# GLA writes the first MLP's normalized input, sample work moves one slot ahead, and weights and tables get other room

## What was changed

GLA itself computes the RMSNorm with `g_pre_mlp` for every row tile once its residual is done (`hm_square` on ACT, `hm_rstd` on GpSimd, `hm_scale` on DVE) and stores bf16 rows `xh`. Tiles 5 and on are taken from the residual buffer; tiles 0 to 4 are loaded again from `xa` in slots 8 to 12. MLP 0 loads `xh` into the room of `facc` and transposes straight from there; it has no norm of its own ahead of the up-projections. The sample step of group t+1 runs in slot t, the sample rows' output comes before that of tile 15, and the first two weight blocks of each kind of MLP 0 are loaded during the last GLA slots, in the room of GLA projection weights that are no longer needed. The S5 tables alternate between two buffers. The `ident` tile stays in place for all phases.

```diff
 TILES = SEQ // 128
+
+SPOS = TILES - 1
+
+def pos(t):
+
+    return t if t < SPOS else TILES
+
+def tile_at(p):
+
+    return p if p < SPOS else ("S" if p == SPOS else TILES - 1)
+
+def rows_at(p):
+    return 64 if p == SPOS else 128
+
+HM_FIRST = 5
+
+def hm_slot(t):
+
+    return ([t - 2] if t >= HM_FIRST + 2 else []) + ([t - HM_FIRST - 3] if HM_FIRST + 3 <= t < 2 * HM_FIRST + 3 else [])
+
+HM_ORDER = [p for t in range(TILES) for p in hm_slot(t)] + [14, 15, 16]
+HM = {p: k for k, p in enumerate(HM_ORDER)}
+
+def hm_done(p):
+    return 17 + HM[p] + 1
...
-        for t in range(TILES):
-            nxt = self.vr(t + 1) if t + 1 < TILES else []
-            order += nxt + [("U", t, p) for p in range(2)]
-            order += [("sI", t), ("sU", t, 0), ("sU", t, 1)] + gla_slot_front(t)
+        order += self.sample(0)
+        for t in range(TILES - 1):
+            order += self.vr(t + 1) + [("U", t, p) for p in range(2)]
+            order += self.sample(t + 1) + gla_slot_front(t)
             order += [("op", t - 1)] if t > 0 else []
-        order += [("op", 15), ("op", 16)]
+        order += [("op", 14), ("U", 15, 0), ("U", 15, 1), ("op", 15), ("op", 16)]
         for use in order:
...
     m = Mem()
-    with region(nc, "g") as (sb, ps):
-        m.ident = sb("ident", [128, 128], BF16)
-        m.win = sb("win", [128, 8, GIN], BF16)
-        m.wout = sb("wout", [128, 8, D], BF16)
+    free = [[BASE, AT["ident"]], [AT["ident"] + 256, AT["wu0"]], [AT["hn0"], TOP]]
+
+    def at(n, shape, dt, offset):
+        return nc.alloc_sbuf_tensor_at(f"{n}_g", shape, dt, offset=offset)
+
+    def sb(n, shape, dt):
+        size = -(-math.prod(shape[1:]) * (2 if dt == BF16 else 4) // 32) * 32
+        part = next(x for x in free if x[1] - x[0] >= size)
+        part[0] += size
+        return at(n, shape, dt, part[0] - size)
+
+    with region(nc, "g") as (_, ps):
+        m.ident = at("ident", [128, 128], BF16, AT["ident"])
+        m.wqk, m.wv = at("wqk", [128, 8, 1024], BF16, AT["wu0"]), at("wv", [128, 8, 1024], BF16, AT["wd0"])
+        m.wr, m.wout = sb("wr", [128, 8, 1024], BF16), sb("wout", [128, 8, D], BF16)
+        m.wgl = sb("wgl", [128, 8, 16], BF16)
...
     for t in range(TILES):
-        if t > 0:
-            store_S0(t - 1)
-        if t + 1 < NB:
-            load_S0(t + 1)
+        store_S0(t)
+        if t + 2 < NB:
+            load_S0(t + 2)
         if t >= 2:
             store_x(t - 2)
         if t > 0:
+            for p in hm_slot(t - 1):
+                store_hm(p)
+        if 1 <= t <= 6:
...
+        if t >= 8:
+            load_xr(t - 1)
         if t + 12 <= TILES:
             load_x(t + 12)
         if t == 6:
-            sp.wait_ge(s.hn, 16)
+            sp.wait_ge(s.hn, 17)
+            sp.dma_start(out=m.gpre[:], in_=bc_rows(T["g_pre_mlp"][0:1, :])).then_inc(s.gate_in, 16)
+        if t + 1 in range(HM_FIRST + 3, 2 * HM_FIRST + 3):
+            load_again(t - HM_FIRST - 2)
+        if t == 13:
+            sp.wait_ge(s.ring_dve, RING.emptied(("q", 3, 3)))
             sp.dma_start(out=m.identf, in_=T["ident_f"]).then_inc(s.const2_in, 16)
+            load_xr(15)
+            load_xr(16)
+    sp.wait_ge(s.Tfin, 4)
+    sp.dma_start(out=T["glap"].rearrange("h k v -> k h v"), in_=m.T[:, :, :]).then_inc(s.S0_out[0], 16)
     store_x(14)
-    load_xr(16)
-    store_S0(15)
-    sp.wait_ge(s.Tfin, 4)
-    sp.dma_start(out=T["glap"].rearrange("h k v -> k h v"), in_=m.T[:, :, :]).then_inc(s.S_out, 16)
+    store_hm(13)
+    store_hm(14)
     store_x(15)
+    store_hm(15)
     store_x(16)
-    sp.wait_ge(s.S0_out[0], 16 * 8)
+    store_hm(16)
+    sp.wait_ge(s.S0_out[0], 16 * 9)
     sp.wait_ge(s.S0_out[1], 16 * 8)
-    sp.wait_ge(s.S_out, 16)
     for i in range(2):
         sp.wait_ge(s.xr_out[i], 16 * (9 - i))
+        sp.wait_ge(s.hm_out[i], 16 * (9 - i))
     bar.close(sp, 1)
...
+    def o_sample():
+        pe.wait_ge(s.og, SPOS)
+        pe.wait_ge(s.ring_dve, RING.emptied(("sI", 15)))
+        pe.wait_ge(s.const2_in, 16 * 6)
+        for h in range(H):
+            pe.matmul(m.po[0:64, h, :], lhsT=m.attS[:, h, :], rhs=m.vS[:, h * DV:(h + 1) * DV], start=True, stop=False)
+            for hv in range(2):
+                ins = pe.matmul(m.po[0:64, h, hv * 128:(hv + 1) * 128], lhsT=m.oTs[:, 2 * h + hv, :], rhs=m.identf, start=False, stop=(hv == 1))
+        ins.then_inc(s.o_full, 1)
...
-    for t in range(TILES):
-        if t + 1 < TILES:
-            vr("v", t + 1)
+    sample(0)
+    for t in range(TILES - 1):
+        vr("v", t + 1)
         attention(t)
         k_trans(t)
-        if t + 1 < TILES:
-            vr("r", t + 1)
+        vr("r", t + 1)
         o_tile(t)
         if t > 0:
             o_trans(t - 1)
-        sample(t)
+        sample(t + 1)
         if t + 10 <= TILES:
             hn_trans(t + 10)
         for use in gla_slot_front(t):
             proj(use)
         if t > 0:
             out_proj(t - 1)
-    pe.wait_ge(s.og, 16)
-    pe.wait_ge(s.ring_dve, RING.emptied(("sI", 15)))
-    pe.wait_ge(s.const2_in, 16 * 6)
-    for h in range(H):
-        pe.matmul(m.po[0:64, h, :], lhsT=m.attS[:, h, :], rhs=m.vS[:, h * DV:(h + 1) * DV], start=True, stop=False)
-        for hv in range(2):
-            ins = pe.matmul(m.po[0:64, h, hv * 128:(hv + 1) * 128], lhsT=m.oTs[:, 2 * h + hv, :], rhs=m.identf, start=False, stop=(hv == 1))
-    ins.then_inc(s.o_full, 1)
+    attention(15)
+    k_trans(15)
+    o_sample()
+    o_trans(14)
+    out_proj(14)
+    o_tile(15)
     o_trans(15)
     out_proj(15)
...
+    def hm_square(p):
+        k, n = HM[p], rows_at(p)
+        if p < HM_FIRST:
+            act.wait_ge(s.x_in[p % 2], x_again(p))
+        else:
+            act.wait_ge(s.xo, p + 1)
+        if k >= 2:
+            act.wait_ge(s.hm_out[k % 2], 16 * (k // 2))
+        src = m.xt[p % 2] if p < HM_FIRST else m.xrow[p]
+        act.activation(out=m.hm[k % 2][0:n, :], in_=src[0:n, :], func=AF.Square, scale=1.0 / 32, accum_out=m.stat3[0:n, k % 4:k % 4 + 1]).then_inc(s.presq, 1)
...
+        for p in hm_slot(t):
+            hm_square(p)
+    op_square(13)
+    state(15)
+    act.wait_ge(s.tb_full, TRANS[("kin", 16)] + 1)
+    act.copy(out=m.kinT[1][:, :, :], in_=m.tb[:, 0:H, :]).then_inc(s.kinT, 1)
+    o_square(15)
+    o_copy(14)
     op_square(14)
     o_square(16)
     o_copy(15)
+    hm_square(13)
     op_square(15)
     o_copy(16)
+    hm_square(14)
     op_square(16)
+    hm_square(15)
+    hm_square(16)
     bar.close(act, 1)
...
+    def hm_scale(p):
+        k, n = HM[p], rows_at(p)
+        dve.wait_ge(s.rs_pre, 34 + 2 * k + 2)
+        if k == 0:
+            dve.wait_ge(s.gate_in, 16 * 4)
+        src = m.xt[p % 2] if p < HM_FIRST else m.xrow[p]
+        dve.scalar_tensor_tensor(out=m.hm[k % 2][0:n, :], in0=src[0:n, :], scalar=m.rs3[0:n, k % 4:k % 4 + 1], in1=m.gpre[0:n, :], op0=ALU.mult, op1=ALU.mult).then_inc(s.hn, 1)
...
+    def hm_rstd(p):
+        k, n = HM[p], rows_at(p)
+        j = k % 4
+        pool.wait_ge(s.presq, 17 + k + 1)
+        pool.tensor_scalar(out=m.stat3[0:n, j:j + 1], in0=m.stat3[0:n, j:j + 1], scalar1=EPS, scalar2=None, op0=ALU.add).then_inc(s.rs_pre, 1)
+        pool.wait_ge(s.rs_pre, 34 + 2 * k + 1)
+        pool.tensor_tensor(out=m.rs3[0:n, j:j + 1], in0=m.stat3[0:n, j:j + 1], in1=m.mhalf[0:n, 0:1], op=ALU.pow).then_inc(s.rs_pre, 1)
 
...
+        if t % 4 == 3:
+            turned(t + 1)
         if t + 11 <= TILES:
             rstd_pre(t + 11)
+        if t == 12:
+            pool.wait_ge(s.ring_full, RING.full(("q", 3, 3)))
+            load_wu(0)
+            load_wu(1)
+        for p in hm_slot(t):
+            hm_rstd(p)
+    rstd_post(13)
+    residual(13)
+    rstd_o(15)
     rstd_post(14)
+    rstd_o(16)
     residual(14)
-    rstd_o(16)
+    hm_rstd(13)
+    pool.wait_ge(s.ring_full, RING.full(("v", 15, 1)))
+    load_wd(0)
+    load_wd(1)
     rstd_post(15)
     residual(15)
+    hm_rstd(14)
     rstd_post(16)
     residual(16)
+    hm_rstd(15)
+    hm_rstd(16)
...
-    q.tab = r[:, 3072:4096].rearrange("p (r q n) -> p r q n", r=2, q=4)
+    wide = nc.alloc_sbuf_tensor_at("qtab1_m", [128, 1024], F32, offset=AT["gpre"])
+    q.tab = [x.rearrange("p (r q n) -> p r q n", r=2, q=4) for x in (r[:, 3072:4096], wide[:, :])]
...
     elif op == 2:
-        if j > 0:
-            dve.wait_ge(s.tab_out, 16 * j)
+        if j > 1:
+            dve.wait_ge(s.tab_out, 16 * (j - 1))
...
     j -= 1
     act.wait_ge(s.tab, 8 * j + 8)
     for r in range(2):
-        act.activation(out=q.tab[:, r, :, :], in_=q.tab[:, r, :, :], func=AF.Sin, scale=SC, bias=q.bias[:, 0:1]).then_inc(s.tab_sin, 1)
-    act.wait_ge(s.tab_sin, 2 * j + 2)
-    act.dma_start(out=T["tab_dr"][j], in_=q.tab.rearrange("p r q n -> p (r q n)")).then_inc(s.tab_out, 16)
+        act.activation(out=q.tab[j % 2][:, r, :, :], in_=q.tab[j % 2][:, r, :, :], func=AF.Sin, scale=SC, bias=q.bias[:, 0:1]).then_inc(s.act, 1)
+    act.wait_ge(s.act, 5 + 2 * j + 2)
+    if j > 0:
```

(164 more changed lines are left out.)

141 lines of the change are left out of this document (60 added, 81 removed).

## The program it belongs to

```python
def _trunk(x, gla_h0, s5_h0_re, s5_h0_im, prm):
    for i in range(DEPTH):                      # DEPTH = 2: GLA, then S5
        h = _rmsnorm(x, prm['g_pre_mix'][i])
        if i % N_MIXERS == 0:
            m, st = _gla_mixer(h, gla_h0[j], ...)
        else:
            m, sr, si = _s5_mixer(h, s5_h0_re[j], s5_h0_im[j], ...)
        x = x + _rmsnorm(m, prm['g_post_mix'][i])
        h = _rmsnorm(x, prm['g_pre_mlp'][i])
        f = jnp.square(jax.nn.relu(h @ prm['w_up'][i])) @ prm['w_down'][i]
        x = x + _rmsnorm(f, prm['g_post_mlp'][i])
```

## Where the time went without the edit

| | |
|---|---|
| time before, median of 3 | 1947.48 us |
| profiled execution | 1940.88 us |
| its span on the slowest core (core 1) | 1939.3 us |
| PE busy | 1639.4 us (85%) |
| DVE, ACT, POOL busy | 869.3, 794.2, 740.4 us |
| chain that ended last | PE 70%, DVE 10%, DMA 6%, ACT 5%, issue 5% |
| busy PE by slice of 48.5 us (tenths) | 2778787984469989999997397889999999999996 |
| granted clock by slice (tenths) | 9788889987579989999999698779999999999998 |

### Its profile

One profiled execution on the slowest core, in us unless ns is written; L12 is line 12 of the kernel. 1 busy time (PEld: TensorE's weight loads), 2 busy tenths in 40 slices (PEclk: granted clock), 3 DMA queues, 4 the chain that ended last, 5 costly groups with the idle time before them and its releaser, 6 DMA issues.

```text
span 1939.3 us, 28842 instructions; the slowest of 8 cores (1924.3 to 1939.3 us)
## 1 busy us (share of the span) xinstructions
PE 1639.4 (85%) x9472; PEld 820.3 (42%) x9472; DVE 869.3 (45%) x1151; ACT 794.2 (41%) x1563; POOL 740.4 (38%) x688
## 2 busy tenths in 40 slices
PE   2778787984469989999997397889999999999996
PEld 1334343442234434444443145544444544445443
DVE  3464545443420456665246146765561134432235
ACT  3255444342446243224453254433346532233453
POOL 2064545563307777666634103354551000000034
PEclk9788889987579989999999698779999999999998
DMA  9732322334651333424245757644633212212145
GB/s 191 162 88 98 99 82 94 110 120 123 165 118 30 67 71 86 78 56 87 66 153 169 178 168 142 174 115 119 164 115 82 41 25 44 42 25 44 22 152 174
DMA packets 102830, 200.70 MB, mean 103 GB/s; under 512 B 9936, under 2 KB 54112, under 8 KB 102688
## 3 DMA queue, kind: packets, MB, share of 16 engines
q1 hardware_dynamic: 67744, 146.25, 24.3%
q0 software_dynamic: 33712, 48.29, 16.8%
q10 hardware_dynamic: 1232, 4.33, 0.6%
HBM read 189.58 MB, written 57.54 MB: 127 GB/s over the span
## 4 chain that ended last, share of the span: by engine, by line
PE 70%; DVE 10%; DMA 6%; ACT 5%; issue 5%; POOL 1%; SPq 1%; POOLq 0%; ACTq 0%; DVEq 0%
PE psd_m L1464 24%; PE psu_m L1444 21%; PE ring_g L447 5%; PE ring_g L513 4%; PE big_s L1963 4%; PE ring_g L436 3%; PE big_s L1830 2%; DMA win_s<-s_w_in 1%; DMA xt_m<-xa_p 1%; DMA S_g<-xp 1%; DVE hn_m L2229 1%; DMA tab_dr<-qar_m 1%; DVE hn_m L1540 1%; DVE mt_s L2222 1%; DVE S_g L808 1%
## 5 line engine op out<-in xcount | busy, mean ns | idle before, releaser
L1464 PE MATMUL psd_m<-wd_m,aT_m 128*128 128x512 bf16 (+1 forms) x2176 | 481.2, 382 | 15.4 <-DVE facc_m L1566 11.1
L1444 PE MATMUL psu_m<-hT_m,wu_m 128*128 128x424 bf16 (+4 forms) x2560 | 474.5, 347 | 15.3 <-ACT ar_m L1502 15.0
L1566 DVE TENSOR_TENSOR facc_m<-psd_m,facc_m 128x1024 f32<-128x1024 f32 (+1 forms) x204 | 249.5, 1224 | 503.7 <-PE psd_m L1464 503.5
L1502 ACT ACTIVATE ar_m<-psu_m 128x424 bf16<-128x424 f32 (+4 forms) x320 | 166.0, 521 | 489.3 <-PE psu_m L1444 485.9
L1444 PEld LDWEIGHTS psu_m<-hT_m,wu_m 128*128 128x128 bf16 x2560 | 250.3, 99 | 236.8 <-issue 36.1
L1464 PEld LDWEIGHTS psd_m<-wd_m,aT_m 128*128 128x128 bf16 (+1 forms) x2176 | 212.7, 99 | 279.1 <-issue 61.2
L1493 ACT ACTIVATE aT_m<-ar_m 128x424 bf16<-128x424 bf16 (+4 forms) x320 | 168.2, 546 | 1.5 <-ACT qar_m L1265 1.5
L1610 POOL TENSOR_TENSOR facc_m<-facc_m,xt_m 128x1024 f32<-128x1024 f32 (+1 forms) x34 | 79.9, 2351 | 148.0 <-DVE facc_m L1556 148.0
L447 PE MATMUL ring_g<-win_g,hT_g 128*128 128x512 bf16 x512 | 116.8, 381 | 0.1
L1576 POOL DMA_DIRECT2D wu_m<-w_up x32 | 24.8, 777 | 232.2 <-PE psu_m L1444 186.2
L1217 POOL TENSOR_TENSOR qar_m<-qar_m 128x512 bf16<-128x512 f32 x64 | 83.6, 1307 | 44.4 <-DMA xb_dr<-qar_m 22.3
(11 more groups left out here) (329 smaller groups left out, 2298.3 us busy)
## 6 DMA issues: line engine op xcount, KB each, us to landing
wu_m<-w_up POOLq DMA_DIRECT2D x32, 512.0 KB, 9.0
xt_m<-xa_p SPq DMA_DIRECT2D x32, 512.0 KB, 5.0
wd_m<-w_down POOLq DMA_DIRECT2D x16, 1024.0 KB, 9.9
xr_g<-xp SPq DMA_DIRECT2D x18, 512.0 KB, 3.5
S_g<-sg SPq DMA_DIRECT2D x16, 512.0 KB, 4.3
glas<-S_g SPq DMA_DIRECT2D x16, 512.0 KB, 3.9
xa_p<-xr_g SPq DMA_DIRECT2D x16, 512.0 KB, 2.8
xb_p<-facc_m SPq DMA_DIRECT2D x16, 512.0 KB, 3.0
```

Source lines behind the costliest of these rows:

```text
L1444: ins = pe.matmul(m.psu[k % 2][:, 0:n], lhsT=m.wu[w % 2][:, kc, f % 4 * 128:(f % 4 + 1) * 128], rhs=m.hT[:, kc, t0:t0 + n], start=(kc == 0 ...
L1464: ins = pe.matmul(m.psd[kd % 2][0:n, half * 512:(half + 1) * 512], lhsT=a_rows(m, b, bi, f, i), rhs=m.wd[(b + f // 4) % 2][:, f % 4, half ...
L1502: act.activation(out=m.ar[k % 2][:, 0:n], in_=m.psu[k % 2][:, 0:n], func=AF.Relu).then_inc(s.relu, 1)
L1566: dve.tensor_tensor(out=m.facc[0:n, i, :], in0=m.psd[kd % 2][0:n, :], in1=m.facc[0:n, i, :], op=ALU.add).then_inc(s.f, 1)
```

## Expected

At the passage from GLA to MLP 0, TensorE, the longest engine, was taken to wait for loads and norms. 1947.5 - 54 (passage) - 12 (tables) + 6 (added work) = 1887.5 us; predicted 1888, 1866 to 1914 in 8 cases of 10.

## Measured

Faster: a run takes 3.0% less time than it did.

The changed kernel takes 0.9695 of the time before, with a 95% interval of 0.9673 to 0.9717. It took 1882.92, 1886.82 and 1887.5 us, against 1940.46 to 1947.48 us (median 1945.28) for five runs of the kernel before in the same measurement. The profiled execution took 1882.92 us.

What follows compares the result with a forecast made beforehand.

Steps and rivals of the forecast that it cites:

- The passage: From GLA to MLP 0's first down-projection: with the norms taken out, 61 us in place of 115.5, a gain of about 54.
- The stall of the forecast: In the passage into MLP 0: S5 parameters, queued behind ten tiles of rows, hold ACT before its first activation; 6 us of stalls.
- GLA, forecast to lose 6 us: Added work in GLA: 5 us for 17 squares, scalings and bf16 stores in the slots, 1 us net at GLA's end.
- a small risk: At GLA's end: the weight loads move into the tail; no time was put on it in the sum.
- The part given back: At GLA's end: last tile's norm and store mostly given back by a shorter tail, sample rows no longer last; 1 us net.
- strongest way to a slower kernel: Late-slot attention waits (about 3 us in each of 9), tail stores 15 us late, low clock in up-projections (30 us): about 1955 us.
- The tables: Over all of MLP 0: a second S5 table buffer takes the table store off the path in rounds that stall; 12 us gained.

## Review

### Why the prediction was right in the total, and where its terms were off

The main cause of the gain is that MLP 0 no longer runs the chain load, square, reciprocal, scaling, transpose for each tile ahead of its up-projections. From the first row load after GLA's barrier to the first down-projection (the passage) the kernel before took 115.35 us and the changed one 53.05. With the norm alone put back in MLP 0, and the weights as early as in the changed kernel, it took 106.15 us and the kernel 0.9949 of the time before, against 0.9695 for the whole change.

**The passage, forecast at 61 us and a gain of 54, measured 53.05 and a gain of 62.3.** The mechanism was right and the term too small. The forecast added 17 us for the transposes, 34 for the 160 up-projection matmuls, 4 until the first rows land and 6 of stalls. The first two were priced by durations from the kernel before, 1.01 us for eight transposes and 6.77 us for 32 matmuls, from a stretch in which TensorE waited and the granted clock was 0.66 on average. On the slowest core of the changed kernel the transposes took 10.91 us and the up-projections 29.21 us, 40.1 in place of 51. There 32 matmuls took 5.73 us, at a granted clock of 0.90 in the 20 us after the first row arrived and 1.00 in the next 20; with the norm back in MLP 0 the clock was 0.50 and 0.67 there and 32 of them took 7.63 us. The Trainium skill's page "TensorE: Matmul & The Clock Gate", Part 1, says that the idle state of the engine's clock is the halved one and that activity releases it; the trace agrees, with 0.50 in the window without a matmul and 1.00 in the busy passage.

The other two terms came to 13.3 us in place of 10. From the first row load to the first transpose it took 7.3 us where 4 had been forecast. The stall of the forecast was a wait of ACT for the S5 parameters. On the slowest core that wait ended at 507.02 us, when the first up-projections, begun at 506.56, were still running, so it held nothing; on two other cores the load of the parameters is on the chain (7.72 and 7.14 us), with passages no longer than 54.3 us. What the forecast left out is the passage's end, 4.7 us in which ACT works for the S5 tables before it copies the first down-projection.

**Contention of rows and weights.** It was not the cause of the long passage: with the early weight loads undone the passage took 63.1 us. The ratio was 0.9665 (0.9622 to 0.9709), an interval that overlaps that of the whole change (0.9673 to 0.9717). Of the 10 us by which the passage is longer with the weights late, 6.35 come back at GLA's end.

**GLA, forecast to lose 6 us, lost 16.3.** This step failed. The forecast had 5 us for the norm in the slots; 6.3 us for norm and store of the last tile at GLA's end, of which the new order of the sample rows would give back all but 1; and the weight loads moved into GLA as a small risk, at nothing in the sum. Measured, GLA up to its last output projection grew by 6.95 us and the tail, the stretch from there to the first row load, from 10.8 to 20.15 us.

- The norm itself cost about what the forecast had for it before anything was given back (5 + 6.3 = 11.3 us). With the weights late, MLP 0's loads started at 482.3 us with the norm in GLA and at 471.0 without it: 11.3 us, of which 7.85 in the tail. With the weights early they started at 489.2 and 474.9 us: 14.3 us.
- The part given back did not come. With the norm and the weights in their old places and only the order of the sample rows and the tables kept, the loads started at 471.0 us against 472.35 before, and the tail was 10.05 us against 10.8. That is 1.35 us where 5.3 had been counted on, and less than the 3.1 us by which this start differs between profiles of kernels with the same GLA.
- The weight loads were not free. With them late and the norm kept, the loads started at 482.3 instead of 488.65 us: 6.35 us.

The three add up to the loss: 11.3 - 1.35 + 6.35 = 16.3 us. Two things go with the cost of the weights. GpSimd spent 3.08 us on issuing the four loads of up-projection weights, on the chain of all eight cores. And bf16 stores landed late: the slowest one after 7.6 to 11.3 us on the eight cores with the weights early and 4.0 to 5.0 us with them late; there are two bf16 buffers, and ACT, whose queue also holds GLA's own work, waited 10.4 to 16.6 and 5.9 to 9.1 us for them. The order of the stores at GLA's end has a part as well: with the final state's store put behind two of the bf16 stores, the tail was 16.65 us instead of 20.15, with no measurable change of the whole time.

The forecast's strongest way to a slower kernel had 3 us of waiting in each of nine late slots, 15 us of late stores at GLA's end and 30 us of a low clock. The slots lost 6.95 us in all, the tail 9.35, and the mean clock in the passage rose from 0.66 to 0.88.

**The tables, forecast at 12 us, measured 12.85.** With one table buffer alone put back, the stretch from the first to the last down-projection of MLP 0 took 461.2 us, against 448.9 with two and 461.75 before. This term was right, though one table store of 6.69 us is still on the chain of the slowest core.

**The sum.** 54 + 12 - 6 = 60 us had been forecast and 62.3 + 12.85 - 16.3 = 58.9 measured. The total was that close by luck: a gain 8.3 us too small and a loss 10.3 us too small cancelled.

**What stays open.** How the norm's cost in GLA divides between in-order waits of DVE and GpSimd and the landing of stores in the slots before the last was not taken apart, nor was the weights' cost between GpSimd's issuing and the late stores; more than two bf16 buffers in GLA were not tried. The norm came back to MLP 0 together with f32 rows in three buffers. On the slowest core of that kernel the row loads hold the chain for 10.3 us, against 5.88 us in the changed one, so the loads explain little, but they were not changed alone.

### What to carry to other kernels

Where a phase begins with a per-tile chain over several engines and TensorE idles between tiles, doing that chain in the phase before can gain more than the idle time, since TensorE's own work may run at a higher granted clock: here the passage's transposes and up-projections took 40.1 us in place of 53.1, at a mean clock of 0.88 in place of 0.66. The work does not become free where it is put: with two output buffers, a store that lands late holds the engine that writes the next row, so price the landing time of the stores, not only the instructions (the norm of 17 tiles cost 11.3 us, and 14.3 us with the weight loads beside it). Do not count on a reordering to pay for it before it is measured alone: here it gave 1.35 us where 5.3 had been counted. Loading weights early, into a stretch that has stores and the issuing engine on its critical path, may give back most of what it gains: 10 us gained after the barrier and 6.35 lost ahead of it.

### What the runs showed of the hardware

A 256 KB bf16 store of 128 rows landed after 7.6 to 11.3 us at the slowest, over the eight cores, when the first weight blocks were loaded at the same time, and after 4.0 to 5.0 us when they were not; the median store took 3.2 to 3.7 us and 3.2 to 4.3 us. GpSimd spent 3.08 us on issuing four weight loads. A load of MLP 0's first up-projection weights was on the chain for 18.87 us when it was issued together with the bf16 row loads. The same 136 transposes and 160 matmuls kept TensorE busy for 53.1 us at a mean granted clock of 0.66 and for 40.1 us at 0.88.
